# Head norms of two branches moved from GpSimd to VectorE, and twelve gate matmuls placed ahead of the first scores

## The edit

- B's norm: VectorE squares and sums (one reduction) inside projection tile 16, ScalarE takes the root there, VectorE inverts and scales; in tile 17 it multiplies by the gated gain. The exponentials for lambda move to the same place. The selection steps of these two tiles (eleven) are left to later.
- D's norm: VectorE does it in four pieces in the units NB+2, NB+3, NB+8 and NB+9 (NB is 32), in place of their selection steps. Units of C and the first eight of A take two steps as before, the later units of A three (before: two).
- GpSimd computes no norm any more. The load of C's bias waits for no norm.
- The first twelve gate matmuls stand ahead of the first scores of the stage; before, they stood between the scores of unit 1 and the transposes of unit 0.

```diff
@@ -254,6 +254,10 @@
     ends = sb("ends", [P, 2, NT, NH], 201.25)
     decay = sb("decay", [P, 3, NT, NH], 201.5)
     inv = sb("inv_b", [P, NH], 205)
+    sq = sb("sq_b", [P, NT * NH, HD], 155.25)
+    ms = sb("ms_b", [P, NT * NH], 205.5)
+    squares_summed, roots = sem("squares_summed_b"), sem("roots_b")
+    s.y_ready = sem("y_ready")
     s.gainB, s.gainD = sb("gainB", [P, W], 197.25), sb("gainD", [P, W], 198.25)
     s.lam_in, s.lam = sb("lam_in", [P, 4, DI], 199.25), sb("lam", [P, 8], 204.875)
 
@@ -520,8 +524,6 @@
                 act.wait_ge(prep_ready, n + 2)
                 nc.scalar.activation(kt[:, 2 * n:2 * n + 2, :].rearrange("p t n -> p (t n)"),
                                      psum[:, n % 2, :], ACT.Copy).then_inc(prep_taken, 1)
-            act.wait_ge(lam_ready, 1)
-            nc.scalar.activation(s.lam[:, 2:4], s.lam[:, 0:2], ACT.Exp).then_inc(lam_ready, 1)
             act.wait_ge(b_arg, 1)
             nc.scalar.activation(decay[:, :, :, :], decay[:, :, :, :], ACT.Exp).then_inc(prep_taken, 1)
             for i in range(T_QC, NTT):
@@ -529,6 +531,12 @@
                 if 0 <= b < NT:
                     act.wait_ge(b_arg, b + 2)
                     nc.scalar.activation(ex[b % 2][:, :, :], ex[b % 2][:, :, :], ACT.Exp).then_inc(b_exp, 1)
+                if b == NT:
+                    act.wait_ge(squares_summed, 1)
+                    nc.scalar.activation(ms[:, :], ms[:, :], ACT.Sqrt, bias=eps[:, 0:1],
+                                         scale=1.0 / HD).then_inc(roots, 1)
+                    act.wait_ge(lam_ready, 1)
+                    nc.scalar.activation(s.lam[:, 2:4], s.lam[:, 0:2], ACT.Exp).then_inc(lam_ready, 1)
                 tile_out(i)
 
         @block.vector
@@ -653,9 +661,6 @@
                                     ALU.subtract)
             nc.vector.tensor_tensor(decay[:, 2, 1:NT, :], ends[:, 0, 1:NT, :], ends[:, 0, 0:NT - 1, :],
                                     ALU.subtract).then_inc(b_arg, 1)
-            dve.wait_ge(lam_ready, 2)
-            link(nc.vector.tensor_tensor(s.lam[:, 4:5], s.lam[:, 3:4], s.lam[:, 2:3], ALU.subtract))
-            link(nc.vector.tensor_scalar(s.lam[:, 4:5], s.lam[:, 4:5], -0.2, None, ALU.add))
             s.select(link, 3)
 
             def b_exponent(b):
@@ -717,8 +722,27 @@
                     b_norm(b - 1)
                 if b < NT:
                     b_exponent(b)
+                heads = s.q1[:, :, :].rearrange("p c (n d) -> p (c n) d", d=HD)
+                if b == NT:
+                    link(nc.vector.tensor_tensor(sq[:, :, :], heads, heads, ALU.mult))
+                    nc.vector.tensor_reduce(out=ms[:, :], in_=sq[:, :, :], axis=AX.X, op=ALU.add
+                                            ).then_inc(squares_summed, 1)
                 s.split_low(dve, i + 1)
-                s.select(link, 4)
+                if b < NT:
+                    s.select(link, 4)
+                elif b == NT:
+                    dve.wait_ge(roots, 1)
+                    link(nc.vector.reciprocal(ms[:, :], ms[:, :]))
+                    link(nc.vector.tensor_tensor(heads, heads, ms[:, :].unsqueeze(2).to_broadcast([P, NT * NH, HD]),
+                                                 ALU.mult))
+                else:
+                    dve.wait_ge(gain_ready, 1)
+                    yy = s.q1[:, :, :].rearrange("p c (t n) -> p c t n", n=P)
+                    nc.vector.tensor_tensor(yy, yy, s.oB[:, :, :].rearrange("p t (c n) -> p c t n", c=2),
+                                            ALU.mult).then_inc(s.y_ready, 1)
+                    dve.wait_ge(lam_ready, 2)
+                    link(nc.vector.tensor_tensor(s.lam[:, 4:5], s.lam[:, 3:4], s.lam[:, 2:3], ALU.subtract))
+                    link(nc.vector.tensor_scalar(s.lam[:, 4:5], s.lam[:, 4:5], -0.2, None, ALU.add))
                 if b < NT:
                     dve.wait_ge(b_scores, 3 * b + 3)
                     dve.wait_ge(b_masked, b + 1)
@@ -728,7 +752,7 @@
                                                    in0=psum[:, 1, :], scalar=HD ** -0.5,
                                                    in1=ex[b % 2][:, :, :].rearrange("p h n -> p (h n)"),
                                                    op0=ALU.mult, op1=ALU.mult).then_inc(b_weights, 1)
-                s.select(link, 3 if i + 1 < NTT else 0)
+                s.select(link, 3 if b < NT else 0)
 
         @block.tensor
         def _(pe):
@@ -971,14 +995,14 @@
     stat = sb("stat", [P, 4, 8], 205.125)
     sums = sb("sums", [P, 2, NH, 2], 205.25)
     inv = sb("inv", [P, NH], 205.375)
-    ms = {"B": sb("msB", [P, NT * NH], 205.5), "D": sb("msD", [P, NT * NH], 205.625)}
+    ms = sb("msD", [P, NT * NH], 205.625)
     eps = sb("eps2", [P, 1], 205.875)
 
     bias_in = sem("bias_in")
     scores_ready, stats_ready, exp_done = sem("scores_ready"), sem("stats_ready"), sem("exp_done")
     diff_ready, pt_ready, pt_copied = sem("diff_ready"), sem("pt_ready"), sem("pt_copied")
     pv_done, out_normed = sem("pv_done"), sem("out_normed")
-    squares_summed, roots, inverse, y_ready = sem("squares_summed"), sem("roots"), sem("inverse"), sem("y_ready")
+    squares_summed, roots, y_ready = sem("squares_summed"), sem("roots"), s.y_ready
 
     gain_ready, band_ready = s.gain_ready, sem("band_ready")
     aneg_ready, mask_ready = sem("aneg_ready"), sem("mask_ready")
@@ -1091,7 +1115,6 @@
                     sp.dma_start(s.ys[at * CAP:(at + N_OV // 7) * CAP, :].rearrange("(b p) n -> p b n", p=CAP),
                                  zeros[:, :].unsqueeze(1).to_broadcast([CAP, N_OV // 7, DM])).then_inc(zeros_stored, 16)
                 if k == 9:
-                    sp.wait_ge(y_ready, 1)
                     sp.dma_start(bias[:, :, :], bass.AP(s.shifted.tensor, P - 1,
                                                         [[NH * 768 - 1, P], [768, NH], [1, BAND]])).then_inc(bias_in, 16)
                 for n, at in ((0, 12), (1, 41)):
@@ -1122,49 +1145,16 @@
             pool.memset(mask01[0:CH, CH:P], NEG)
             pool.memset(mask01[0:CH, 3 * P - CH:3 * P], NEG).then_inc(mask_ready, 1)
 
-            def head_norm(kind, n, waits):
-
-                if waits is not None:
-                    sem_, value = waits
-                    pool.wait_ge(sem_, value)
-                yy = q_of[kind][:, :, :].rearrange("p c (n d) -> p (c n) d", d=HD)
-                q = sq[:, :, :]
-                link(pool.tensor_tensor(q, yy, yy, ALU.mult))
-                half = HD // 2
-                while half:
-                    ins = pool.tensor_tensor(q[:, :, 0:half], q[:, :, 0:half], q[:, :, half:2 * half], ALU.add)
-                    if half > 1:
-                        link(ins)
-                    half //= 2
-                ins.then_inc(squares_summed, 1)
-                pool.wait_ge(inverse, n + 1)
-                link(pool.tensor_tensor(yy, yy, ms[kind][:, :].unsqueeze(2).to_broadcast([P, NT * NH, HD]), ALU.mult))
-
             pool.memset(zeros[:, :], 0.0).then_inc(zeros_ready, 1)
-            head_norm("B", 0, None)
-            yy = q_of["B"][:, :, :].rearrange("p c (t n) -> p c t n", n=P)
-            pool.tensor_tensor(yy, yy, s.oB[:, :, :].rearrange("p t (c n) -> p c t n", c=2), ALU.mult).then_inc(y_ready, 1)
 
             pool.wait_ge(bias_in, 16)
             link(pool.tensor_scalar(bias[:, :, :], bias[:, :, :], 8.0, 0.0, ALU.mult, ALU.add))
             pool.memset(bias[0:CH, :, BAND - CH:BAND], NEG)
             pool.memset(bias[CH:P, :, 0:CH], NEG).then_inc(band_ready, 1)
-            head_norm("D", 1, (out_normed, NT))
-            yy = q_of["D"][:, :, :].rearrange("p c (t n) -> p c t n", n=P)
-            pool.tensor_tensor(yy, yy, gainD[:, :].rearrange("p (c n) -> p c n", c=2).unsqueeze(2)
-                               .to_broadcast([P, 2, NT, P]), ALU.mult).then_inc(y_ready, 1)
 
         @block.scalar
         def _(act):
             link = chained(act, s.act_chain)
-
-            def root(n):
-
-                kind = "BD"[n]
-                act.wait_ge(squares_summed, n + 1)
-                act.wait_ge(aneg_ready, 1)
-                nc.scalar.activation(ms[kind][:, :], sq[:, :, 0:1].rearrange("p n o -> p (n o)"), ACT.Sqrt,
-                                     bias=eps[:, 0:1], scale=1.0 / HD).then_inc(roots, 1)
 
             def gate_store(k):
 
@@ -1196,10 +1186,11 @@
                     buf = pbuf[bufs(u)[0]][:, 0:wd]
                     nc.scalar.activation(buf, buf, ACT.Exp, bias=stat[:, u % 4, 0:1], scale=-1.0,
                                          accum_out=sums[:, b % 2, h, 0:1]).then_inc(exp_done, 1)
-                if u == 2:
-                    root(0)
                 if u == NB + 6:
-                    root(1)
+                    act.wait_ge(squares_summed, 1)
+                    act.wait_ge(aneg_ready, 1)
+                    nc.scalar.activation(ms[:, :], ms[:, :], ACT.Sqrt, bias=eps[:, 0:1],
```

(31 more changed lines are left out.)

## The program it belongs to

```python
def rmsnorm(x, g, eps=1e-6):
    y = x * lax.rsqrt(jnp.mean(x * x, axis=-1, keepdims=True) + eps)
    return y * g
def head_rmsnorm(x, g):                      # over the 64 elements of each head
    return rmsnorm(x, g.reshape(x.shape[-2:]))
# B, at its end:   sigmoid(o_pre) * head_rmsnorm(hs, mnorm_g)
# D:   lam = exp(sum(lp[0] * lp[1])) - exp(sum(lp[2] * lp[3])) + lam_init
#      a = p[:, :, 0] - lam * p[:, :, 1];  out = a @ v
#      head_rmsnorm(out, dnorm_g) * (1 - lam_init)
# A:   _, sel = lax.top_k(score, 256), then softmax attention over the selected keys
gates = jax.nn.sigmoid(h @ w_gate)           # four gates of 1,024 x 1,024
mixed = jnp.sum(gates * jnp.stack([y_a, y_b, y_c, y_d] @ w_branch), axis=2)
```

## Where the time went without the edit

| what | value |
|---|---|
| time, median of 3 runs | 1932.52 us (1931.39 to 1932.65) |
| profiled execution, its own time | 1933.49 us |
| its span | 1931.7 us |
| TensorE (PE) busy | 1775.5 us (92%) |
| VectorE (DVE) busy | 1426.3 us (74%) |
| ScalarE (ACT) busy | 907.3 us (47%) |
| GpSimd (POOL) busy | 227.1 us (12%) |

### Profiler output for the unedited kernel

The page is one execution under the profiler, slowest core; times in us unless marked ns, Lnnn a source line. Parts: engine busy times, 40 slices in busy tenths (PEclk is TensorE's granted clock), DMA queues, the critical chain, the costliest instruction groups (busy, mean ns, idle before and its releaser), DMA issues. The chain is left out here.

```text
span 1931.7 us, 24170 instructions
## 1 busy us (share of the span) xinstructions
PE 1775.5 (92%) x8818; PEld 1362.4 (71%) x8818; DVE 1426.3 (74%) x2014; ACT 907.3 (47%) x1143; POOL 227.1 (12%) x165
## 2 busy tenths in 40 slices
PE   7999999989999999999998879939999999999980
PEld 7768877767777777777776657736777777777760
DVE  5678666678788886677626665568999999999966
ACT  5533111133334444334435440017777777877752
POOL 1100000030000030000001320001122212211103
PEclk9999999999999999999998989959999999999995
DMA  4111121112443321312205641077999999999937
GB/s 191 66 44 50 41 86 64 46 46 69 149 140 123 110 65 47 135 61 93 69 30 201 234 173 44 33 293 285 391 397 400 398 399 397 403 395 396 405 134 280
DMA packets 75644, 356.64 MB, mean 185 GB/s; under 512 B 8521, under 2 KB 11081, under 8 KB 49193
## 3 DMA queue, kind: packets, MB, share of 16 engines
q1 hardware_dynamic: 66088, 321.97, 44.6%
q0 software_dynamic: 5888, 20.97, 3.4%
q10 hardware_dynamic: 3584, 12.58, 1.6%
HBM read 299.53 MB, written 55.97 MB: 184 GB/s over the span
## 5 line engine op out<-in xcount | busy, mean ns | idle before, releaser
L2206 DVE TENSOR_TENSOR wa_lo<-wa,w_hi 128x2048 fp32r<-128x2048 f32 x128 | 289.8, 2286 | 15.5 <-ACT w_hi L2119 14.1
L2119 ACT ACTIVATE w_hi<-wa 128x2048 fp32r<-128x2048 f32 x128 | 244.6, 1915 | 63.1 <-PE psum L2064 36.4
L1363 PE MATMUL psum<-h_hi,w_hi 128*128 128x512 f32 x512 | 226.0, 441 | 2.5 <-ACT gate_out L1174 1.6
L1363 PE MATMUL psum<-h_hi,w_lo 128*128 128x512 f32 x512 | 204.5, 399 | 0.0
L1363 PE MATMUL psum<-h_lo,w_hi 128*128 128x512 f32 x512 | 203.2, 397 | 0.0
L167 DVE MAX8 top<-sel 128x8 f32<-128x384 f32 (+5 forms) x192 | 171.2, 892 | 3.5
L2213 DVE TENSOR_TENSOR wb_lo<-wd,w_hi 128x2048 fp32r<-128x2048 f32 x64 | 143.9, 2289 | 34.6 <-ACT w_hi L2128 34.6
L2048 PE MATMUL psum<-w_hi,xT_hi 128*96 128x512 f32 x512 | 164.6, 402 | 5.1 <-DVE wa_lo L2206 5.1
L165 DVE MATCH_REPLACE8 sel<-top,sel 128x384 f32<-128x384 f32 (+5 forms) x192 | 168.2, 876 | 0.0
L2048 PE MATMUL psum<-wa_lo,xT_hi 128*96 128x512 f32 x512 | 161.2, 396 | 0.0
L2048 PE MATMUL psum<-w_hi,xT_lo 128*96 128x512 f32 x512 | 160.8, 395 | 0.0
(11 more groups left out here) (361 smaller groups left out, 3465.3 us busy)
## 6 DMA issues: line engine op xcount, KB each, us to landing
wa<-expert_up SPq DMA_DIRECT2D x128, 1024.0 KB, 10.2
wd<-expert_down SPq DMA_DIRECT2D x64, 1024.0 KB, 10.4
w<-w_gate SPq DMA_DIRECT2D x32, 512.0 KB, 4.1
gate_pre<-gate_out SPq DMA_DIRECT2D x64, 256.0 KB, 3.9
gate<-gate_pre SPq DMA_DIRECT2D x32, 512.0 KB, 4.8
ys<-yo ACTq DMA_DIRECT2D x32, 384.0 KB, 6.9
w<-w_T SPq DMA_DIRECT2D x18, 512.0 KB, 3.7
ys<-zeros SPq DMA_DIRECT2D x7, 1152.0 KB, 5.9
```

The lines of the kernel that those rows point to most:

```text
L1363: ins = nc.tensor.matmul(psum[:, 7, :], w[:, k, :], x[:, k, half * 512:(half + 1) * 512], start=(n == 0), stop=(n == BURST - 1))
L2119: nc.scalar.activation(hi_a(j, q).rearrange("p c m n -> p (c m n)"), wa[j][q][:, :, :, :].rearrange("p c m n -> p (c m n)"), ACT.Copy).the ...
L2206: nc.vector.tensor_tensor(wa_lo[j][q][:, :, :, :].rearrange("p c m n -> p (c m n)"), wa[j][q][:, :, :, :].rearrange("p c m n -> p (c m n)" ...
```

## Expected

The prediction took TensorE to set the time in the attention stage. It summed 6.8 us back and 4.5 us lost to 2.3 us faster, 1930.2 us, 8 in 10 between 1925.0 and 1934.5 us.

## Measured

New time over old: 1.0054, so slower.

| kernel | median | against the kernel before, with 95% interval |
|---|---|---|
| before | 1931.44 us (7 runs) | |
| changed | 1942.39 us (7 runs) | 1.0054 (1.0043 to 1.0065) |

The account below looks back on a forecast made before the run.

Parts of the forecast that it names:

- uses up its slack: Last branch, from about 880 us: a third selection step of 1.3 us per unit fills VectorE's idle time, 2 us lost.
- The stall by GpSimd: Start of attention: GpSimd's last norm products slow two small VectorE operations by about 7.8 us; some 6 us come back.
- 2.9 us of quicker VectorE work: Start of attention: VectorE, undisturbed, gains 2.9 us, set against the 2.7 us by which the gates delay the scores.
- The norms in the projection tiles: Last projection tiles: four VectorE operations of some 2.3 us replace eleven selection steps and cost nothing.
- The time under 1 us: Second norm, near 700 us: under 1 us comes back, as TensorE hardly waits there.
- the delay of the scores: Start of attention: twelve gate matmuls ahead of the scores delay them by 2.7 us.
- the half clock: First transposes: they start about when they did, after a longer pause, probably at half clock, 2.5 us lost.
- my terms for the start: Start of attention: some 6 us back, 2.5 us lost at half clock; scores 2.7 us later, VectorE 2.9 us quicker.
- My rival for slower: Selection steps make VectorE the limit over twenty units, 0.5 us each; start clock costs 3 us: about 1938.5 us; slower 0.16.

## Looking back

### Why the prediction was wrong

The forecast was 2.3 us faster, and the kernel became 10 to 11 us slower (1.0054 times the time before).

**The main cause: nineteen selection steps moved into the last attention branch.** From the ninth unit of that branch to the first of its last block the changed kernel took 13.7 us longer than the kernel before; I had put these steps at 2 us. With them left out the changed kernel took 1922.4 us instead of 1942.4 us, with 16.0 us of the difference in these twenty units. With nothing but these steps moved in the old kernel the time rose by 0.81%, to 1948.1 us, with 15.8 us in the same units.

The step that failed was that a third selection step in each unit only "uses up its slack", the idle time of VectorE there, for 2 us in all. I read VectorE's 6.7 idle us from 880 to 900 us as room for five steps of 1.3 us, and as a sum it nearly is. But what counts is where the idle time lies. A normalisation (a reciprocal and a product, at L1234 and L1235) ends each block of four units; VectorE does it two units into the next block. VectorE's timeline in the kernel before, from one normalisation to the next:

```profile
882.49 0.18 DVE L1234 RECIPROCAL inv<-sums 128x4 f32<-128x4 f32 x1
...
891.18 0.69 DVE L1283 CUSTOM_DVE_ANT_0 pbuf<-psum,sel 128x512 f32<-128x512 f32 x1 [5.12 <-issue]
...
899.97 0.69 DVE L1283 CUSTOM_DVE_ANT_0 pbuf<-psum,sel 128x512 f32<-128x512 f32 x1 [1.30 <-issue]
...
903.30 0.18 DVE L1234 RECIPROCAL inv<-sums 128x4 f32<-128x4 f32 x1 [0.16 <-PE psum L1348]
```

Of the idle time, 5.12 us lie at the first unit of the new block, behind one normalisation, and only 1.30 us between that unit and the next normalisation. (The view names no releaser for these waits; in the changed kernel the wait at the same unit is put down to TensorE's scores.) In the three blocks after this one it is 2.42, 4.78 and 5.20 us behind and 1.94, 2.48 and 3.08 us ahead. The added steps were put ahead: three of them, one in each unit from the first of a block up to the normalisation, are 3 x 1.25 = 3.75 us. At the first normalisation of the stretch, TensorE, which must not overwrite the block's sums until then, waited 3.61 us where it had waited 0.22 us. It waited at four of the normalisations, in both kernels, and these waits grew from 3.8 to 12.9 us. VectorE, meanwhile, stood idle for 15.0 us in the same stretch.

The clock fell as well. TensorE's granted mean from 870 to 900, 900 to 960 and 960 to 1020 us fell from 1.00, 1.00 and 0.97 to 0.94, 0.97 and 0.94. As an estimate, that is 0.06 x 30 + 0.03 x 60 + 0.03 x 60 = 5.4 us of work at full clock. Waits and clock together, 9.1 + 5.4 = 14.5 us, come within a us of the 13.7 us. When one of the three steps, the one in the unit of the normalisation, was put behind it, with all work kept, the waits fell to 7.3 us, the twenty units took 6.2 us less and the kernel 1936.3 us. So this much is shown to be order. That the steps in the two units ahead make the rest is argued from their durations, and which of the pauses costs clock is open: with the shorter waits about as much clock was lost (means of 0.94, 0.91 and 1.00).

**The stall by GpSimd was read rightly.** I expected some 6 us back from two small VectorE operations that took 3.66 and 4.71 us while GpSimd multiplied, and 2.9 us of quicker VectorE work before that. With the norms moved and the gates left in their old place, the fifth unit of the stage came 8.3 us earlier (27.4 for 35.7 us after the last projection matmul); with the selection steps alone moved it came at 35.7 us, so these steps have no part in it. The first operation had ended with GpSimd's first product, at 431.20 + 3.66 = 434.86 us for 434.85. GpSimd's adds and this product, and a MAX8 of VectorE during the adds, in the kernel before:

```profile
411.04 6.60 POOL L1135 TENSOR_TENSOR sq<-sq 128x1024 f32<-128x1024 f32 x6
431.23 3.62 POOL L1141 TENSOR_TENSOR q<-q,msB 128x2048 f32<-128x2048 f32 x1 [13.59 <-DVE msB L1294]
```

```profile
413.74 0.83 DVE L167 MAX8 top<-sel 128x8 f32<-128x640 f32 x1
```

The Trainium skill, "SBUF — State Buffer", section "Who interferes with whom", says that a VectorE instruction with two inputs in SBUF contends with a GpSimd instruction that reads SBUF, and that one with at most one such input, outside certain modes, does not. The trace agrees with both halves: the operation that took 3.66 us has two inputs beside its scalar, and the MAX8 with its one input took 0.83 us while GpSimd was adding, as at 418.63 us with GpSimd at rest.

**The norms in the projection tiles were free, as expected.** Their four large operations took 2.29 us each, and the last projection matmul started at 404.11 us instead of 404.05. The second norm, too, cost nothing in its new place: the sixteen units that hold its four pieces took 66.6 us in both kernels. The time under 1 us that I expected back there did not show.

**The gates: mechanism and size were right.** I expected the first transposes where they had been (416.77 for 416.60 us) and gates at half clock behind them. Both came. I had put the delay of the scores at 2.7 us and the half clock at 2.5 us, 5.2 us together. Against the kernel with only the gates put back (1936.9 us, 5.5 us less) it was 5.1 us by the fifth unit: there the transposes start 10.1 us after the last projection matmul, for 12.7, and without a pause. I had called the delay even with the 2.9 us of quicker VectorE work; these 2.9 us came from the norms and were to be had without the gates. So the norms gave 8.3 us, for some 6 + 2.9 expected, and the gates took 5.1. What is left, 3.2 us, is close to the 3.5 us that my terms for the start came to.

The sum then reads: 3.2 us gained by the fifth unit, 4.2 us by the ninth unit of the last branch, 13.7 us lost after it; 2.2 us more, in the mix stage of the one execution that was profiled, stay unexplained. My rival for slower named the right part, VectorE as the limit there, but at 0.5 us a unit; it was 0.7 us (13.7 / 20), and by lateness rather than load.

### What to carry to other kernels

Idle time of an engine in a stretch is not a budget: see on which side of the result that another engine waits for it lies. Work that fills gaps belongs behind such a result, not ahead of it; moving one step of 1.25 us behind it, in each block of four units, gave 6 us back. And filler ahead of the first link of a chain delays the whole chain: put behind that link, the same twelve matmuls filled the wait, and the kernel took 5.5 us less.

### What the runs showed of the hardware that was not expected

- The lower clock comes with some pauses and not with others. In the kernel before it follows a pause of 3.02 us at 439.67 us, with gates every 0.43 us, the pitch of 1.2 GHz. But the twelve gates ahead of a pause of 2.25 us at 416.60 us start every 0.43 us, and those behind it every 0.23 us, at the full clock of 2.4 GHz. In the kernel with the gates put back behind the scores, the twelve gates of the start run at half that clock too, and this costs 0.3 us at most: VectorE has the first weights ready at 412.64 us and the transposes start at 412.95 us.
- A VectorE operation on one element in each partition took 3.66 us instead of 0.22 us, because of a GpSimd instruction that worked on 2,048: it ended when that instruction did (434.86 for 434.85 us), so it paid for the rest of the other's work and not for its own size. Without the GpSimd instruction, in the changed kernel, it took 0.22 us.
